# Two token tiles alternating product by product in the granules of an FP32 transformer kernel

### Which function is being tuned?

```python
def first_block(x, mem, ...):
    h = _rmsnorm(x, g_mix[l])
    proj = h @ w_in[l]                      # q, k, v, gates of three branches
    ...                                     # GLA, forgetting and cross attention
    for i, y_b in enumerate((y_gla, y_fox, y_mem)):
        term = gates[..., i * D_MODEL:(i + 1) * D_MODEL] * (y_b @ w_branch[l, i])
        merged = term if merged is None else merged + term
    x = x + merged @ w_out[l]
    h2 = _rmsnorm(x, g_ffn[l])
    return x + (silu(h2 @ w_ffn_gate[l]) * (h2 @ w_ffn_up[l])) @ w_ffn_down[l]

def second_block(x, ...):                   # layer 0: retention, layer 1: MoBA attention
    for i in range(DEPTH_2):
        h = h + rms_norm(mixers[i](rms_norm(h, pre), w_in, w_out), post)
        h = h + rms_norm(sq_relu_mlp(rms_norm(h, mpre), w_up, w_down), mpost)
```

### What does the change do?

Inside a granule the loop over token tiles becomes the innermost one: each of the 12 products is made for tile 0 and then for tile 1, before the next. The waits for both banks stand ahead of the first product of a unit. `half_done` is raised by the last product of tile 0, which is now the last but one of the granule. The products, their number and the order of the additions within each bank are as they were. `tile_by_tile`, the first unit and the columns are not touched.

```diff
             def granule(slot, lo_value, th, tl, kts, pair, first, last, read_out):
 
                 pe.wait_ge(lo_ready, lo_value)
-                for t in range(2):
-                    if first:
-                        read_out(t)
-                    mm = half_granule(slot, th, tl, kts, pair, t, first, last)
-                    if t == 0 and last:
-                        mm.then_inc(half_done, 1)
+                if first:
+                    read_out(0)
+                    read_out(1)
+                for j, kt in enumerate(kts):
+                    for q, (a, w) in enumerate(((th, Wh), (th, Wl), (tl, Wh))):
+                        for t in range(2):
+                            mm = nc.tensor.matmul(ps[2 * pair + t][:, :], a[:, kt, t * P:(t + 1) * P], w[:, slot, j, :],
+                                                  start=(first and j == 0 and q == 0),
+                                                  stop=(last and j == len(kts) - 1 and q == 2))
+                            if t == 0 and last and j == len(kts) - 1 and q == 2:
+                                mm.then_inc(half_done, 1)
                 mm.then_inc(gran_used, 1)
```

### Where does the old version spend its time?

The page is one execution under the profiler, slowest core; times in us unless marked ns, Lnnn a source line. Parts: engine busy times, 40 slices in busy tenths (PEclk is TensorE's granted clock), DMA queues, the critical chain, the costliest instruction groups (busy, mean ns, idle before and its releaser), DMA issues.

```text
span 1128.6 us, 14165 instructions
## 1 busy us (share of the span) xinstructions
PE 1119.4 (99%) x5380; PEld 931.5 (83%) x5380; DVE 710.8 (63%) x721; ACT 634.5 (56%) x787; POOL 212.0 (19%) x127
## 2 busy tenths in 40 slices
PE   8999999999999999999999999999999999999998
PEld 7788888888888888888778888888888888888886
DVE  5745668775655544694348568984465776798442
ACT  6655566644867643644487375663355545566331
POOL 1434700000434310000023013320015100333000
PEclk9999999999999999999999999999999999999999
DMA  9645444554554555655435455555555334465630
GB/s 355 231 168 183 135 164 159 198 188 183 187 199 172 194 187 179 233 224 187 149 112 191 164 193 198 192 218 188 193 195 195 123 134 168 157 216 186 224 112 37
DMA packets 30501, 205.14 MB, mean 182 GB/s; under 512 B 3624, under 2 KB 3792, under 8 KB 6768
## 3 DMA queue, kind: packets, MB, share of 16 engines
q1 hardware_dynamic: 28752, 198.75, 49.2%
q0 software_dynamic: 1696, 5.64, 1.6%
HBM read 203.33 MB, written 1.05 MB: 181 GB/s over the span
## 4 chain that ended last, share of the span: by engine, by line
PE 96%; DVE 1%; issue 1%; DMA 1%; ACT 1%; SPq 0%; DVEq 0%; POOLq 0%; POOL 0%; ACTq 0%
PE ps L696 75%; PE ps L1192 8%; PE ps L1194 4%; PE aux L768 3%; PE aux L983 1%; PE ps L818 1%; PE aux L969 1%; DMA mrows<-in_mem 1%; PE aux L1130 0%; PE aux L1081 0%; DVE Wl L1874 0%; PE aux L1141 0%; PE aux L1144 0%; PE aux L1143 0%; DVE prob L2075 0%
## 5 line engine op out<-in xcount | busy, mean ns | idle before, releaser
L1874 DVE TENSOR_TENSOR Wl<-raw,Wh 128x2048 fp32r<-128x2048 f32 x184 | 451.9, 2463 | 250.2 <-ACT Wh L1325 249.6
L696 PE MATMUL ps<-Wh,xT 128*128 128x512 f32 x1536 | 486.7, 393 | 0.0
L1325 ACT ACTIVATE Wh<-raw 128x2048 fp32r<-128x2048 f32 x184 | 349.9, 1906 | 227.7 <-PE ps L696 224.5
L696 PEld LDWEIGHTS ps<-Wh,xT 128*128 128x128 f32 x1536 | 288.4, 188 | 60.4 <-issue 1.2
L696 PE MATMUL ps<-Wl,xT 128*128 128x512 f32 x768 | 298.9, 389 | 0.0
L696 PEld LDWEIGHTS ps<-Wl,xT 128*128 128x128 f32 x768 | 144.3, 188 | 29.4 <-issue 0.5
L1192 PE MATMUL ps<-xT,Wh 128*128 128x512 f32 x384 | 133.6, 394 | 0.0
L1194 PE MATMUL ps<-xT,Wl 128*128 128x256 f32 x384 | 106.4, 277 | 0.0
L696 PE MATMUL ps<-Wh,hTh 128*128 128x512 f32 x256 | 99.7, 389 | 0.0
L696 PE MATMUL ps<-Wh,hTl 128*128 128x512 f32 x256 | 99.6, 389 | 0.0
L696 PE MATMUL ps<-Wl,hTh 128*128 128x512 f32 x256 | 99.6, 389 | 0.0
(11 more groups left out here) (359 smaller groups left out, 1363.2 us busy)
## 6 DMA issues: line engine op xcount, KB each, us to landing
raw<-in_wstream SPq DMA_DIRECT2D x185, 1024.0 KB, 4.7
grow<-in_post_gains POOLq DMA_DIRECT2D x4, 512.0 KB, 6.5
grow<-in_b_gate POOLq DMA_DIRECT2D x6, 256.0 KB, 3.5
mrows<-in_mem SPq DMA_DIRECT2D x2, 512.0 KB, 5.5
raw<-in_wstream SPq DMA_DIRECT2D x2, 512.0 KB, 6.9
x<-in_x SPq DMA_DIRECT2D x1, 1024.0 KB, 13.6
out<-x SPq DMA_DIRECT2D x4, 256.0 KB, 2.0
rdm<-in_ret_decays POOLq DMA_DIRECT2D x1, 768.0 KB, 5.3
```

The source lines that it names most:

```text
L696: mm = nc.tensor.matmul(ps[2 * pair + t][:, :], a[:, kt, t * P:(t + 1) * P], w[:, slot, j, :], start=(first and j == 0 and q == 0), stop=( ...
L1325: nc.scalar.activation(Wh[:, slot, 0:nk, :], raw[:, slot, 0:nk, :], ACT.Copy).then_inc(hi_ready, 1)
L1874: nc.vector.tensor_tensor(Wl[:, slot, 0:nk, :], raw[:, slot, 0:nk, :], Wh[:, slot, 0:nk, :].bitcast(F32), ALU.subtract).then_inc(lo_ready, 1)
```

### How long did it take before?

| what | value |
|---|---|
| time, median of three | 1130.33 us |
| profiled execution: its time, its span | 1130.35 us, 1128.6 us |
| TensorE matmul busy | 1119.4 us, 99% of the span |
| TensorE weight load busy | 931.5 us, 83% |
| VectorE, ScalarE, GpSimd busy | 710.8, 634.5, 212.0 us |
| granted TensorE clock | 0.999 of full speed |
| share of line 696 in the chain that ended last | 75% |

### What happened to the run time?

Change in run time: +0.3%.

The changed kernel takes 1133.64 us (median of nine runs, 1133.37 to 1133.92); in the same rounds the kernel before took 1130.27 us (1129.97 to 1130.62). The ratio is 1.003, 95% interval 1.0022 to 1.0038: 3.4 us slower.

A forecast was written before the change was run, and what follows sets the result against it. The prediction took TensorE, busy for 99% of the span, to bound the kernel. Zero from the alternation plus perhaps half a microsecond of small waits gave 1130.6 us, range 1128.8 to 1133.5.

The forecast's parts named there:

- The distance between matmuls does not depend on the change of bank: TensorE's products: 227 ns a matmul whether banks change every third or every twelfth product, so zero expected from the alternation.
- What starts late, and by how much: Last granule of a unit: tile 0 ends 2.5 us later; follow-up work starts some 1.1 us later, about the first tile's eviction.
- Slack swallows it: Feed-forward unit: GpSimd finishes rows at 344.81, TensorE wants them near 348.3; 3.5 us of slack swallow the 1.1 us.
- The term for such waits: TensorE, where single granules stand next to transposes: perhaps half a microsecond of small waits in all.
- A whole unit lies between a read and the next use: PSUM bank pairs alternate between units, so a whole unit separates a bank's read from its next use; no cost counted.
- Ring slots are freed by the end of a granule: Ring slots: freed by the end of a granule, which does not move; no cost counted.
- The way to the other side: Units with less slack than feed-forward ones each pay about 1.1 us; five give 1136 us; chance of slower 0.17.

### Why was the prediction wrong?

It forecast no change, 1130.6 us; the kernel became 3.4 us slower, 1133.64 us against 1130.27 us.

- **Main cause.** With the products alternating, the last product of token tile 0 comes 11 products (2.5 us) later in each unit, and so does the signal on which VectorE and ScalarE begin to empty its bank. In a handful of units the work behind that reading ends just when TensorE needs it, and TensorE then waits. The kernel before with nothing but this signal moved, no product out of place, took 1133.09 us, 2.85 us more; the changed kernel with the old order back in the last granule of each unit, and in no other, took 1130.64 us. The half microsecond that the moved signal does not bring goes, by the traces, to awaiting both banks at once.
- **"The distance between matmuls does not depend on the change of bank": right.** 48 plain products took 10.92 us alternating and 10.93 us before, 227 ns each. The prediction's second row of plain products, 10.90 us at 251.74, was misread: it is a stretch that goes tile by tile and changes banks every 24 products, which bears out the same point. The Trainium skill, "TensorE: Matmul & The Clock Gate", section "Back-to-back issue gap", gives the isolated gap of a matmul on a warm engine (one granted its full clock) as the columns over 2.4 GHz plus about 2.5 ns, about 216 ns for 512 columns, and says that a stream of weight loads and matmuls does better than that, about 131 ns. The trace does not agree with the second figure: in its stream of weight loads and 512-column matmuls, at a granted clock of 0.999 of full speed, the distance is 227 ns in every order, 5% above the isolated gap.
- **What starts late, and by how much: right in kind.** The prediction put the late start of a unit's follow-up work at about 1.1 us, the eviction of the first tile. In the feed-forward unit GpSimd ended at 344.81 before and at 347.37 after, 2.56 us later, of which 1.87 are TensorE's own delay: 0.7 us. The gates ahead of the second forgetting-branch product (branch_fox1) cost TensorE 1.09 us, the retention gates 1.02.
- **"Slack swallows it": the step that failed.** The slack was read in one feed-forward unit (3.5 us; 2.8 us are left after the change, and those units still cost nothing) and taken for all of the about 45. Elsewhere there was next to none. Before the change VectorE finished the first tile of `merged`, the sum of the gated branches, at about 235.8 us, and branch_fox1, waiting for that bank, began at 235.96, right behind the product that started at 235.68. The trace of the kernel before showed such a string plainly: from 154.83 to 175.66 us its chain runs through ScalarE and VectorE, from a gate to the softmax of the forgetting attention, and not through TensorE, though the list of TensorE's waits names none there. The term for such waits, half a microsecond for all of them, measured 3.4 us. With the change in eight units alone (four gates, one branch product, two retention gates, one projection of the MoBA attention) the kernel took 1133.64 us, the whole loss; with those eight as before and the rest changed it took 1130.98 us.
- **"A whole unit lies between a read and the next use": too coarse.** branch_fox1 goes tile by tile, and only 12 products (2.7 us) lie between the end of the unit that filled its banks before and its own first product. Where the unit between is a single granule of 5.45 us, awaiting both banks ahead of the first product cost 0.53 us by the trace: the first forgetting-branch product (branch_fox0) waited for tile 1's bank 12 products before its old order would have touched it. This wait remained in the kernel that had its last granules in the old order.
- **"Ring slots are freed by the end of a granule": true, and not the point.** The engine that refills the slot was held up: in one projection of the MoBA attention (moba3) ScalarE evicts both tiles and then rounds the next granule, which moved from 881.11 to 884.43 us, 0.4 us more than TensorE's own delay of 2.92.
- The way to the other side that the prediction named, five units with less slack each paying about 1.1 us, is what happened in kind: two places paid 1.0 to 1.1 us and three 0.4 to 0.5 us.

What stays open is small. The five places sum to 3.43 us, less 0.15 us that the profiled run gained at the start, against a measured 3.4 us. The early wait for both banks was never moved alone, and the eight units were moved only together, so what each place cost is read from the traces.

### What carries over to other kernels?

An order of products that finishes two outputs together, where one used to finish half a granule earlier, takes that half granule away from whoever empties the first; it is free only where the follow-up work has slack, and slack is read at each reader that leads back to the bottleneck engine, not at one sample. In a kernel whose bottleneck is busy for 99% of the span, look for the strings of small operations that end just ahead of it (here gates, retention gates and a softmax), and for stretches where the chain that ended last leaves that engine. In this kernel a delay in front of such a string arrived whole: at the retention gates ScalarE's exponential came 1.01 us later beyond TensorE's own delay, and TensorE lost 1.02 us. If alternation is wanted for some other reason, leaving the last granule of a unit in the old order kept it within 0.4 us.

### What did the runs show of the hardware?

ScalarE's operations overlap in the records when it makes them back to back: in the feed-forward unit tile 0 and tile 1 are read 0.94 us apart (338.78 and 339.72) though the two operations of one tile last 0.48 and 0.68 us. Tile 0's signal also comes one product (0.23 us) ahead of tile 1's, so reading both at the end delays the follow-up by 0.7 us and not by the 1.1 us that was forecast. And short waits of TensorE show only in part as idle time: the new ones on `merged` and `RO` that the profile lists sum to 1.9 us, the starts of the same instructions in the two traces slip by 3.4 us, and the recorded matmul busy time of the same 5380 matmuls grew by 2.0 us.
